# Merged attention features of a two-layer trunk: first half normalised and transposed early, second half with its own roots

### What does this kernel compute?

```python
def head_rms_norm(o, g):
    H, d = o.shape[1], o.shape[3]
    return o * lax.rsqrt(jnp.mean(o * o, axis=-1, keepdims=True) + EPS) * g.reshape(1, H, 1, d)

# mixer_block: S = 512 tokens, 6 retention, 5 stick-breaking (sb) and 5 forgetting (fox) heads
o_ret = from_heads(head_group_norm(retention(qr, kr, v_r), g_ret)) * jax.nn.silu(gate_r)
o_sb, o_fx = causal_block_mixers(q_s, k_s, v_s, q_f, k_f, v_f, log_f)
o_sb = from_heads(head_rms_norm(o_sb, g_sb))
o_fx = from_heads(head_rms_norm(o_fx, g_fox))
merged = jnp.concatenate([o_ret, o_sb, o_fx], axis=-1)      # 384 + 320 + 320 features
return merged @ w_out

# each layer
x = x + mixer_block(rmsnorm(x, norm_mix[l]), ...)
x = x + hier_moe(rmsnorm(x, norm_ffn[l]), ...)              # top-2 of 32 experts, SwiGLU
```

### What does the change do?

The first 512 features (6 retention heads, already finished, and sb heads 0 and 1) become a half of their own. The roots of sb 0 and 1 are made during attention, and all four tiles of these two heads are multiplied in one instruction at the end of round 3. The transposes of the first half of all four tiles (`first`) stand directly behind the last value sums and use banks 0 to 3; ScalarE takes them out and rounds them. The other eight heads keep the place after the last head, with roots of their own. Each tile's second half takes one bank instead of two; VectorE takes it out, ScalarE rounds it.

```diff
-OUT_ORDER = [("m", 0), ("m", 1), ("out", 0), ...
+OUT_ORDER = [("first", 0), ("first", 1), ("first", 2), ("first", 3), ("m", 0), ("m", 1), ("out", 0), ...
     for kind, t in OUT_ORDER:
-        for half in range(2):
-            if kind != "route":
+        if kind == "first":
+            job(kind, t, bank=t)
+        elif kind == "m":
+            job(kind, t)
+        elif kind != "route":
+            for half in range(2):
                 job(kind, t, half)
-RMS_STAGES = 2 + 2 * NT
-RMS_RET, RMS_HEADS, RMS_OUT = NT + 1, NT + 2, NT + 3
+RMS_STAGES = 3 + 2 * NT
+RMS_RET, RMS_FIRST, RMS_HEADS, RMS_OUT = NT + 1, NT + 2, NT + 3, NT + 4
+N_FIRST = 2
# ScalarE
+            def first_tile(l, t):
+                b = wait_job(l, "first", t)
+                cols = slice(t * P, (t + 1) * P)
+                for j in range(4):
+                    ins = act.activation(m_rest[:, j, cols], bank[b][:, j * P:(j + 1) * P], ACT.Copy,
+                                         scale=g[l]["g_merged"][:, j:j + 1])
+                ins.then_inc(emptied[b], 1)
+                _, _, _, free = JOBS["first", t]
+                act.wait_ge(emptied[b], CREDIT + l * FREES[b] + free)
+                act.activation(trn_r[:, 0:4, cols], m_rest[:, 0:4, cols], ACT.Copy)
             def merged_tile(l, t):
-                turned(l, "m", "g_merged", t, out=m_rest)
-                for half in range(2):
-                    b, _, _, free = JOBS["m", t, half]
-                    act.wait_ge(emptied[b], CREDIT + l * FREES[b] + free)
+                b, _, _, free = JOBS["m", t]
+                act.wait_ge(emptied[b], CREDIT + l * FREES[b] + free)
                 cols = slice(t * P, (t + 1) * P)
-                act.activation(trn_r[:, :, cols], m_rest[:, :, cols], ACT.Copy).then_inc(m_upper_ready, 1)
+                act.activation(trn_r[:, 4:8, cols], m_rest[:, 4:8, cols], ACT.Copy).then_inc(m_upper_ready, 1)
+                    if h == N_FIRST + 1:
+                        root_of(l, RMS_FIRST, head_stat[0][:, :, first_heads], head_stat[1][:, :, first_heads])
-                rsqrt(l, RMS_HEADS, NT * (N_SB + N_FOX))
+                root_of(l, RMS_HEADS, head_stat[0][:, :, other_heads], head_stat[1][:, :, other_heads])
+                first_tile(l, 0)
+                first_tile(l, 1)
                 merged_tile(l, 0)
+                first_tile(l, 2)
                 merged_tile(l, 1)
+                first_tile(l, 3)
# TensorE
+            def half_turned(l, name, t, first):
+                b = begin(l, name, t)
+                for j in range(4):
+                    k = first + j
+                    ins = pe.transpose(bank[b][:, j * P:(j + 1) * P], nat[:, t, k * P:(k + 1) * P], c["ident"])
+                ins.then_inc(filled[b], 1)
-                    if kind == "m":
-                        pe.wait_ge(merged, l * NT + t + 1)
-                        transposes(l, "m", t)
+                    if kind == "first":
+                        pe.wait_ge(merged, l * (NT + 1) + 1)
+                        half_turned(l, kind, t, 0)
+                    elif kind == "m":
+                        pe.wait_ge(merged, l * (NT + 1) + t + 2)
+                        half_turned(l, kind, t, 4)
# VectorE (rms_heads now multiplies the 8 other heads only)
+            def rms_first(l):
+                o = nat[:, :, W_RET:W_RET + N_FIRST * HD].rearrange("p t (n d) -> p t n d", d=HD)
+                tt(o, o, head_stat[1][:, :, first_heads].unsqueeze(3).to_broadcast([P, NT, N_FIRST, HD]), ALU.mult).then_inc(merged, 1)
+            def other_half(l, t):
+                b = wait_job(l, "m", t)
+                tt(m_rest[:, 4:8, t * P:(t + 1) * P], bank[b][:, :].rearrange("p (j n) -> p j n", j=4),
+                   g[l]["g_merged"][:, 4:8].unsqueeze(2).to_broadcast([P, 4, P]), ALU.mult).then_inc(emptied[b], 1)
+                    if h == N_FIRST:
+                        v.wait_ge(heads_squared, l * (N_SB - 1) + N_FIRST)
+                        heads_mean(first_heads)
+                    if h == N_FIRST + 1:
+                        heads_root(l, RMS_FIRST, first_heads)
+                        rms_first(l)
                 step(head_square_sum(l, "fox", N_SB - 1))
-                mean_rsqrt(l, RMS_HEADS, NT * (N_SB + N_FOX), HD)
+                heads_mean(other_heads)
+                heads_root(l, RMS_HEADS, other_heads)
                 rms_heads(l, 0)
                 rms_heads(l, 1)
-                turned(l, "m", "g_merged", 0, out=m_rest)
+                other_half(l, 0)
                 rms_heads(l, 2)
                 rest_of_merged(l, 0)
-                turned(l, "m", "g_merged", 1, out=m_rest)
+                other_half(l, 1)
...
-                        turned(l, "m", "g_merged", t + 2, out=m_rest)
+                        other_half(l, t + 2)
```

More of the change, by code:

```diff
@@ L94 @@
 BLOCKS = 1280
-OUT_ORDER = [("m", 0), ("m", 1), ("out", 0), ("m", 2), ("out", 1), ("m", 3), ("g", 0), ("out", 2), ("g", 1),
+OUT_ORDER = [("first", 0), ("first", 1), ("first", 2), ("first", 3), ("m", 0), ("m", 1), ("out", 0), ("m", 2), ("out", 1), ("m", 3), ("g", 0), ("out", 2), ("g", 1),
              ("route", 0), ("out", 3), ("g", 2), ("route", 1), ("g", 3), ("route", 2), ("route", 3)]
@@ L385, in trunk @@
         st = sb("st", [P, 3, 48])
-        head_sum = st[:, 2, 0:NT * (N_SB + N_FOX)].rearrange("p (t n) -> p t n", t=NT)
+        head_stat = [st[:, a, 0:NT * (N_SB + N_FOX)].rearrange("p (t n) -> p t n", t=NT) for a in range(3)]
+        head_sum = head_stat[2]
+        first_heads, other_heads = slice(0, N_FIRST), slice(N_FIRST, N_SB + N_FOX)
         fox_stat = sb("fox_stat", [P, 2, N_FOX * NT])
@@ L777, in rsqrt, with root_of @@
             def rsqrt(l, stage, n, at=0):
-                mean, root = st[:, 0, at:at + n], st[:, 1, at:at + n]
+                root_of(l, stage, st[:, 0, at:at + n], st[:, 1, at:at + n])
+            def root_of(l, stage, mean, root):
                 act.wait_ge(rms_ready, l * RMS_STAGES + stage)
@@ L1535, in newton, with newton_of @@
             def newton(n, at):
-                m, y, a = st[:, 0, at:at + n], st[:, 1, at:at + n], st[:, 2, at:at + n]
+                newton_of(*(st[:, i, at:at + n] for i in range(3)))
+            def newton_of(m, y, a):
                 step(tt(a, y, y, ALU.mult))
@@ L1548, in inverse_root, with heads_mean, heads_root @@
                 newton(n, at)
-            def mean_rsqrt(l, stage, n, width):
-                mean(n, width)
-                inverse_root(l, stage, n)
+            def heads_mean(which):
+                v.tensor_scalar(head_stat[0][:, :, which], head_stat[2][:, :, which], 1.0 / HD, EPS, ALU.mult, ALU.add).then_inc(rms_ready, 1)
+            def heads_root(l, stage, which):
+                v.wait_ge(rms_ready, l * RMS_STAGES + stage)
+                v.wait_ge(log_ready, l * RMS_STAGES + stage)
+                newton_of(*(a[:, :, which] for a in head_stat))
             def normalise(t):
@@ L1660, in rms_heads @@
             def rms_heads(l, t):
-                nh = N_SB + N_FOX
-                o = heads(nat[:, t, W_RET:D])
-                tt(o, o, st[:, 1, t * nh:(t + 1) * nh].unsqueeze(2).to_broadcast([P, nh, HD]), ALU.mult).then_inc(merged, 1)
+                o = heads(nat[:, t, W_RET + N_FIRST * HD:D])
+                tt(o, o, head_stat[1][:, t, other_heads].unsqueeze(2).to_broadcast([P, N_SB + N_FOX - N_FIRST, HD]), ALU.mult).then_inc(merged, 1)
+            def rms_first(l):
[5 more added lines that the diff above has]
+                   g[l]["g_merged"][:, 4:8].unsqueeze(2).to_broadcast([P, 4, P]), ALU.mult).then_inc(emptied[b], 1)
             def forget_logits(l):
```

### Where does the old version spend its time?

The page is one execution under the profiler, slowest core; times in us unless marked ns, Lnnn a source line. Parts: engine busy times, 40 slices in busy tenths (PEclk is TensorE's granted clock), DMA queues, the critical chain, the costliest instruction groups (busy, mean ns, idle before and its releaser), DMA issues.

```text
span 1749.9 us, 25351 instructions
## 1 busy us (share of the span) xinstructions
PE 1581.6 (90%) x10238; PEld 1108.2 (63%) x10238; DVE 745.2 (43%) x1482; ACT 384.2 (22%) x843; POOL 175.9 (10%) x129
## 2 busy tenths in 40 slices
PE   5999988999999989888889999889999999889885
PEld 4886867775666645545468778668755666546552
DVE  4434566344433323323443554662553333233224
ACT  5232445320000000000242325443100000000012
POOL 2000140010000000000210003201100000000001
PEclk8999989989999999999989999899899999999998
DMA  7991100277999999999933011030699999999995
GB/s 264 200 235 49 49 1 28 117 288 319 420 421 420 420 421 421 421 421 420 356 123 106 31 49 49 1 125 36 283 416 421 420 420 421 421 421 420 420 421 217
DMA packets 97008, 477.34 MB, mean 273 GB/s; under 512 B 12194, under 2 KB 32674, under 8 KB 47744
## 3 DMA queue, kind: packets, MB, share of 16 engines
q1 hardware_dynamic: 86736, 447.13, 62.8%
q0 software_dynamic: 10160, 28.58, 6.2%
HBM read 453.40 MB, written 30.15 MB: 276 GB/s over the span
## 4 chain that ended last, share of the span: by engine, by line
PE 62%; SPq 17%; DMA 7%; DVE 7%; ACT 4%; issue 2%; POOL 0%; POOLq 0%; DVEq 0%; ACTq 0%
PE bank L1117 21%; SPq L598 17%; PE bank L1275 14%; PE bank L1298 7%; PE bank L1263 5%; PE bank L1173 2%; DMA region_qk<-w_down 2%; DMA trn<-w_down 2%; DMA ring<-w_up 2%; DVE ring_r L1529 2%; PE bank L1241 2%; PE bank L1333 1%; PE bank L1216 1%; PE bank L1159 1%; PE bank L1415 1%
## 5 line engine op out<-in xcount | busy, mean ns | idle before, releaser
L1275 PE MATMUL bank<-ring,work 128*64 128x256 f32 x3456 | 394.5, 381 | 34.3 <-DMA ring<-w_up 15.5
L1275 PEld LDWEIGHTS bank<-ring,work 128*64 128x64 f32 x3456 | 244.6, 137 | 175.5 <-issue 31.9
L1117 PE MATMUL bank<-ring_r,trn_r 128*128 128x384 f32 (+3 forms) x768 | 205.1, 351 | 11.1 <-DVE ring_r L1529 5.0
L1896 DVE COPY work<-bank 128x256 f32<-128x256 f32 x64 | 27.2, 425 | 441.3 <-PE bank L1284 441.3
L1117 PE MATMUL bank<-ring_r 128*128 128x512 f32 (+3 forms) x512 | 183.9, 359 | 0.0
L1117 PE MATMUL bank<-trn_r,ring_r 128*128 128x512 f32 x512 | 171.1, 407 | 12.4 <-DVE ring_r L1529 12.4
L1117 PEld LDWEIGHTS bank<-ring_r,trn_r 128*128 128x128 f32 x768 | 138.5, 191 | 23.6 <-issue 9.0
L1529 DVE TENSOR_TENSOR ring_r<-ring,ring_r 128x1024 fp32r<-128x1024 f32 (+3 forms) x64 | 70.0, 1106 | 141.4 <-ACT ring_r L813 141.3
L1263 PE MATMUL bank<-work_r,nat_r 128*128 128x256 f32 x512 | 123.5, 283 | 0.0
L1117 PEld LDWEIGHTS bank<-trn_r,ring_r 128*128 128x128 f32 x512 | 97.5, 190 | 38.3 <-DVE ring_r L1529 15.0
L1882 DVE RECIPROCAL work<-work 128x256 f32<-128x256 f32 x64 | 112.2, 1753 | 2.2
(11 more groups left out here) (215 smaller groups left out, 2040.7 us busy)
## 6 DMA issues: line engine op xcount, KB each, us to landing
ring<-w_up SPq DMA_DIRECT2D x64, 2048.0 KB, 32.7
ring<-w_gate SPq DMA_DIRECT2D x44, 2048.0 KB, 30.9
region_qk<-w_down SPq DMA_DIRECT2D x22, 2048.0 KB, 32.8
ring<-w_down SPq DMA_DIRECT2D x22, 2048.0 KB, 33.0
v_log<-w_gate SPq DMA_DIRECT2D x20, 2048.0 KB, 33.1
trn<-w_down SPq DMA_DIRECT2D x20, 2048.0 KB, 32.9
ybuf<-zeros POOLq DMA_DIRECT2D x2, 4096.0 KB, 29.5
ring<-w_out SPq DMA_DIRECT2D x4, 2048.0 KB, 8.3
```

The costliest lines, as they stand in the source:

```text
L1117: ins = pe.matmul(dst, lhs, rhs, start=start and n == 0, stop=stop and n == 2)
L1275: ins = pe.matmul(dst[half * CAP:(half + 1) * CAP, 0:256], xt[:, k, column:column + CAP], w[:, h, j, half * 256:(half + 1) * 256], start=k ...
L1896: v.tensor_copy(hidt, bank[5][:, 0:256]).then_inc(E.hidt_ready, 1)
```

### What were the times without the change?

| what | value |
|---|---|
| median of 3 runs | 1753.39 us (1752.11 to 1755.03) |
| profiled execution | 1751.67 us, span 1749.9 us |
| PE (TensorE) busy | 1581.6 us, 90% |
| DVE (VectorE) busy | 745.2 us, 43% |
| ACT (ScalarE) busy | 384.2 us, 22% |
| POOL (GpSimd) busy | 175.9 us, 10% |

### What did the forecast say?

TensorE was taken to wait for the other engines after the last value sum. Gains of 4.0 us a layer, 8.0 in two, less 1.0 for the clock: 1753.4 - 8.0 + 1.0 = 1746.4 us, range 1743 to 1750.5.

### What happened to the run time?

Change in run time: -0.46%.

The kernel after takes 1743.43 us (median of 20 runs, 1739.57 to 1754.54), beside 1752.8 us for the kernel before in 20 runs. The ratio is 0.9954, 95% interval 0.9943 to 0.9965. That is about 8.1 us less, with an interval of 6.1 to 10.0 us. The ratio is an estimate of its own and not the quotient of the two medians, which here would be 0.9947 (9.4 us); the text goes by the ratio. The profiled execution took 1745.83 us, its span is 1744.0 us (before 1749.9).

What follows compares the result with a forecast made beforehand.

Steps and rivals of the forecast that it cites:

- The start of the first projection: Between last value sum and first projection: the start moves from 311.4 to 309.5, 1.9 us earlier in each layer.
- ScalarE as the limit of that start: Behind the roots: ScalarE's two first-half tiles, 1.14 + about 0.6 us each, and another 0.6 set the start, then VectorE's 1.23.
- Fewer transposes between the projections: Behind the first projection's start: tiles 2 and 3 each lose 4 transposes, 8 x 0.129 = 1.0 us a layer.
- The bank for the projection of tile 2: Between the projections: fewer bank turns should free the bank for which tile 2's projection waits 1.1 us.
- The early roots during attention: In attention: added roots and multiply, about 1.5 us of VectorE, fit in its 3.33 us wait between heads.
- The clock: At the projections: gaps of some 1.8 and 2.8 us may lower the clock, costing an estimated 0.5 us a layer.
- Passing on: After the projections: the experts follow the routing, so they should start that much earlier and pass the gain on.

### Why was the prediction right, and where its steps were off?

The kernel became 8.1 us faster (ratio 0.9954, interval 0.9943 to 0.9965), in a range of 1743 to 1750.5 us whose centre was 1746.4, a gain of 7.0. The mechanism came as forecast in the main: an earlier start, fewer transposes, a free bank, less a part that the clock takes back. The sizes were a little off and in part made up for each other. In the profiles the start of the projections in the two layers came 4.45 us earlier and the projections were 4.6 us shorter at full clock (length times granted clock), 9.1 us together where 8.0 was forecast; the clock took back 1.5 of them where 1.0 was forecast.

**The main cause.** TensorE no longer stands idle for the last roots with all of a tile's transposes still to do. The half that doesn't depend on the last heads is normalised during attention and transposed in the idle time, so the projection starts 7.66 and 7.50 us after the last value sum in the two layers, where it was 9.81 and 9.80. The earlier start is 4.45 us of the 7.6 that the profiles show for the two stretches that the change touches. With only the early multiply moved back behind the last roots, and banks and copies left as in the changed kernel, the start went to 11.25 us and the kernel was at 0.9985 (0.9971 to 0.9998) of the one before, against 0.9954 (0.9943 to 0.9965) with it in place. That run also shows that the new order depends on the early multiply: without it the start is later than in the old order, as 24 transposes (5.35 us) then stand behind the multiply instead of 16 (3.65 us). It stays ahead of the old kernel by its shorter projections, whose clock was up from their start.

**The start of the first projection.** The forecast added up ScalarE's two first-half tiles, its last copy of tile 0 and VectorE's remainder, and came to a start 1.9 us earlier a layer; measured 2.15 and 2.30.

**ScalarE as the limit of that start.** The forecast made ScalarE's copies the chain that ends last. This step was half right. In the second layer ScalarE's copies follow each other without a wait and VectorE waits 0.42 us for the last of them. But in the run with each first half turned beside its own tile, ScalarE had one tile's work less before that copy and instead waited 1.72 us for VectorE, and the start came at 7.68 us all the same: there the 12 transposes behind the multiply ran at half clock (2.82 us), and VectorE's part came as late. Two chains of nearly equal length end together, so shortening one of them brought nothing.

**Fewer transposes between the projections.** Forecast 1.0 us a layer. Eight transposes are gone from the stretch of the projections; in the trace of the run that put them back beside their tiles, that stretch was 0.8 and 1.0 us longer at full clock. The term was about right, perhaps a little large. The timed ratio of that run, 0.9946 (0.9926 to 0.9966, 6 runs), can't tell it from the changed kernel.

**The bank for the projection of tile 2.** Forecast: a wait of 1.1 us a layer goes. TensorE used to wait there because VectorE, ahead of emptying tile 3's bank, stood 1.22 us waiting for ScalarE's sum of squares, which it needed for something else. With other banks for the transposes of tile 3, the old kernel lost that wait, and its projections took 1.4 and 1.5 us less at full clock; timed, 0.9987 (0.9970 to 1.0003), the 2.2 us of the forecast, though not clear of no change.

**The early roots during attention.** Forecast: free, within a wait of VectorE of 3.33 us between two heads. The wait shrank to 2.11 us, and the round of attention that took in the early roots and the multiply kept its 15.65 us in the first layer. Attention took 2.2 us longer there in the new profile, but that time was lost before the first added instruction of attention ran. From the first layer's last projection to the second layer's last value sum there were 803.3 us before and 803.1 after.

**The clock.** Forecast: idle gaps of some 1.8 and 2.8 us may still lower it, and it takes back 0.5 us a layer. The gaps were 2.11 and 1.85 us in the first layer, 2.11 and 2.43 in the second. In the first layer the clock took back nothing: the projections of both kernels stand at a granted clock of 0.97. In the second layer the old kernel had 1.00 in its projections, the 2.4 GHz level throughout, and the new one, whose projections begin at the 1.2 GHz level, 0.97. That cost 1.4 us of the stretch (2.4 us of gain at full clock, 0.99 seen). The mean of 0.7 us a layer is not far from the forecast, but neither layer was near it, so the agreement is in part luck. The forecast had read the clock of the old projections in the first layer only.

**Passing on.** The experts follow the routing and the routing follows the projections, so the forecast had a shift there reach the end. It did: from the last projection's end to the end of the span there were 522.8 us before and 522.5 after.

### What carries over to other kernels?

When TensorE waits for a reduction over the last items, look at which of the inputs were final long before: their normalising and transposing can go into idle time of the helpers and of TensorE itself, provided the early work really is done early; the split without it started the projection later than no split (11.25 us against 9.81). And look at what the engine that empties a shared buffer does before it releases it: a 1.1 us wait of TensorE came from VectorE standing 1.22 us for something unrelated, and other banks removed it.

### What did the runs show of the hardware?

The granted clock fell inside attention, and not at the same places in every profile. In the first layer all five stood at 0.50 from 240 to 242 us, for some 6 to 16 us around it; further falls lie at about 218 us (before), 198 us (after), or 272 us (first halves beside their tiles, banks moved). It also fell while TensorE was busy without a gap: one round of 100 matmuls took 15.65 us at 1.00 and 18.81 us at 0.82, with PE busy the whole time in both. The Trainium skill, "TensorE: Matmul & The Clock Gate", Part 1, says that the hardware's observation of activity runs freely and doesn't start with the kernel, so that changes of clock fall at other places from run to run. The traces agree on the scatter; they don't show its cause.

So one profile can mislead on changes of a few microseconds. The kernel with the late multiply had the shortest profiled span of all, 1739.1 us, while its median was 1748.99. Window of its attention rounds, first layer:

```profile
195.00:299.82 104.82, 97.88 (x604) 78.60 (x601) 66.39 (x139) 56.28 (x158) 28.27 (x16) 0.97 0.06 21
```

Of the kernel before:

```profile
195.30:301.65 106.35, 100.09 (x587) 79.62 (x586) 65.16 (x135) 54.26 (x151) 27.07 (x16) 0.92 0.05 19
```

It had a clock of 0.97 where the kernel before had 0.92, and reached the last value sum 1.8 us earlier. Of the 10.8 us between the two spans, 5.8 more lie between the first layer's last projection and the second layer's last value sum, and only 2.9 in the stretches that the edit touches. Stages compared at equal clock told terms of about 1 us apart, where the timed ratio of 12 runs was known only to 2.4 us either way (late multiply) and 2.9 us (banks moved).

The clock can come back behind transposes alone. Second layer of the kernel with the late multiply, from the last value sum to the first projection:

```profile
1156.94:1160.99 4.05, 0.00 (x0) 0.03 (x1) 3.15 (x10) 0.46 (x2) 0.00 (x0) 0.83 0.72 243
1160.99:1166.34 5.35, 5.35 (x24) 4.95 (x24) 1.76 (x4) 3.52 (x11) 0.00 (x0) 0.50 1.01 426
1166.34:1168.19 1.85, 0.00 (x1) 0.00 (x0) 1.75 (x3) 1.82 (x6) 0.00 (x0) 0.98 0.99 412
```

The clock fell while TensorE was idle, stood at 0.50 through 24 transposes, and was up again as they ended, with no other TensorE work in between; its projections then ran at 1.00. The first layer of that kernel did the same. Behind 16 transposes at 0.50 it was up again in the second layer of the kernel before (0.98 in the 1.93 us behind them), but not in its first layer, and in neither layer with the banks moved. In the kernel after, the 16 early transposes ran at 1.00 throughout. The Trainium skill, "TensorE: Matmul & The Clock Gate", Part 4, says that the full clock doesn't engage for its transpose mode. The traces list these transposes as matmuls with the identity and don't show whether that mode was on; if it was, the measurement differs from the page, and it decides.
